# Reordering VectorE work at the start of each attention pair in a hybrid DeltaNet and attention layer

### What is the reference?

```
h = rmsnorm(x, norm_w);  proj = h @ w_in            # split into the parts below
y_a = gated_deltanet(...)                            # 8 heads of 64, chunks of 64
# forgetting attention, 8 heads of 64:
qh = rmsnorm(q, qn_w); kh = rmsnorm(k, kn_w)
c  = cumsum(log_sigmoid(f_logit + f_bias))
s  = qh @ kh.T * dh**-0.5 + c[query] - c[key], causal
o  = softmax(s) @ v
y_b = rmsnorm(o, on_w) * silu(z)
g_a, g_b = split(sigmoid(gate_logit + gate_b))
x  = x + (g_a * (y_a @ w_up_gdn) + g_b * (y_b @ w_up_fox)) @ w_out
out = rmsnorm(x, final_norm_w)
```

### What was edited?

On VectorE, low_part of the keys, out_gate and add_squares of the pair before move behind the first four row_max and spread_max; in the steps v = 2 and v = 3 the operations on z move ahead of the second row_max of the step. add_squares now stands ahead of out_gate, and the waits that count u_step follow. TensorE's fills around the third and fourth max_scores become 4 and 4 from 3 and 5. ScalarE's out_norm and VectorE's out_y of the first half move one step later. SyncE issues the first load of q and k ahead of the small load of rows.

```diff
--- before.py
+++ after.py
@@ -1399,8 +1399,8 @@
                         sp.wait_ge(fsum_mm, p + 1)
                     load_fox(fv, 2, p, v_loaded)
 
+                load_qk(0)
                 sp.dma_start(mst[0:H * NT, P:2 * P], rows_dram[2].rearrange("h (j p) -> (h j) p", p=P)).then_inc(c_rows, 16)
-                load_qk(0)
                 load_up(0)
                 load_raw(1)
                 load_v(0)
@@ -1415,7 +1415,7 @@
                     if v == 0 and p + 1 < PAIRS:
                         load_qk(p + 1)
                     if v == 0 and p:
-                        sp.wait_ge(u_step, 4 * p - 1)
+                        sp.wait_ge(u_step, 4 * p)
                         load_fox(fz, 3, p, fz_loaded)
                     if v == 4 and p:
                         store_y(p - 1, 1)
@@ -1675,7 +1675,7 @@
                             row_norms(p + 1)
                         if v == 7:
                             sum_square(2 * p)
-                        if v == 9:
+                        if v == 10:
                             out_norm(2 * p)
                     if g == STEPS + 2:
                         out_norm(2 * PAIRS - 1)
@@ -1873,7 +1873,7 @@
                 def out_y(p, h):
                     n = 2 * p + h
                     cols = half_cols(h)
-                    dve.wait_ge(u_step, 2 * n + 2 - h)
+                    dve.wait_ge(u_step, 2 * n + 2)
                     dve.wait_ge(t_act, 2 * n + 2)
                     nc.vector.tensor_tensor(u_buf[:, cols], u_buf[:, cols], fac[:, :], ALU.mult).then_inc(yb_done, 1)
 
@@ -1901,32 +1901,28 @@
                         if s == 0:
                             if p:
                                 low_part(p, 0)
-                            row_max(p, 0)
-                            row_max(p, 1)
+                            for i in range(4):
+                                row_max(p, i)
+                            spread_max(p, 0)
                             if p:
                                 low_part(p, 1)
-                                out_gate(p - 1, 1)
-                            row_max(p, 2)
-                            row_max(p, 3)
-                            spread_max(p, 0)
                         if v >= 1 and slot(v - 1)[1] and v != 6:
                             if v == 7:
                                 add_weights(p, 5)
                             add_weights(p, v - 1)
                         if 0 <= v < 4:
                             row_max(p, 4 + 2 * v)
-                            row_max(p, 5 + 2 * v)
-                            if v == 0 and p:
-                                add_squares(2 * p - 1)
                             if v == 2:
                                 dve.wait_ge(z_act, 3 * p + 1)
                                 nc.vector.tensor_scalar(fv, fv, LN_MAX, 1.0, ALU.min, ALU.add).then_inc(z_step, 1)
                             if v == 3:
                                 dve.wait_ge(z_act, 3 * p + 3)
                                 nc.vector.scalar_tensor_tensor(fz, fz, fox_nw["o"], fv, ALU.mult, ALU.mult).then_inc(z_step, 1)
-                    if g == STEPS + 1:
-                        out_gate(PAIRS - 1, 1)
-                        add_squares(2 * PAIRS - 1)
+                            row_max(p, 5 + 2 * v)
+                    if s == 0 and p and g < STEPS or g == STEPS + 1:
+                        q = min(p, PAIRS)
+                        add_squares(2 * q - 1)
+                        out_gate(q - 1, 1)
                     for u in gates_through(g - 1):
                         if u >= 2:
                             plus(u, gate[:, :])
@@ -1940,9 +1936,9 @@
                                 normalise(p + 1, 0)
                             add_squares(2 * p)
                             out_gate(p, 0)
-                        if v == 10:
-                            if p + 1 < PAIRS:
-                                normalise(p + 1, 1)
+                        if v == 10 and p + 1 < PAIRS:
+                            normalise(p + 1, 1)
+                        if v == 11:
                             out_y(p, 0)
                     if g == STEPS + 3:
                         out_y(PAIRS - 1, 1)
@@ -2192,7 +2188,7 @@
 
                 def square_sums(p, h):
                     n = 2 * p + h
-                    pe.wait_ge(u_step, 2 * n + 1 + h)
+                    pe.wait_ge(u_step, 2 * n + 1)
                     if h == 0:
                         pe.wait_ge(den_sq, 2 * p + 1)
                     elif p + 1 < PAIRS:
@@ -2240,11 +2236,11 @@
                     max_scores(p, 1)
                     if p:
                         weight_sums(p - 1, 1)
-                    fill(3)
+                    fill(4)
                     max_scores(p, 2)
                     max_scores(p, 3)
                     turn_values(p, 0)
-                    fill(5)
+                    fill(4)
                     turn_max(p, 0)
                     for v in range(4):
                         max_scores(p, 4 + 2 * v)
```

### What does the profiler show before the change?

The page is one execution under the profiler, slowest core; times in us unless marked ns, Lnnn a source line. Parts: engine busy times, 40 slices in busy tenths (PEclk is TensorE's granted clock), DMA queues, the critical chain, the costliest instruction groups (busy, mean ns, idle before and its releaser), DMA issues.

```text
span 1004.2 us, 15520 instructions
## 1 busy us (share of the span) xinstructions
PE 959.4 (96%) x6224; PEld 731.1 (73%) x6224; DVE 604.2 (60%) x949; ACT 463.8 (46%) x847; POOL 20.7 (2%) x28
## 2 busy tenths in 40 slices
PE   3899999999999999999899999999999999999997
PEld 2777787778888877777666656666665888888886
DVE  6366658799999733333268576786764342328162
ACT  7346645632555534432345655547454534234141
POOL 1000001120000000000000000000000000000000
PEclk9999999999999999999899999999989999999999
DMA  6111361139222672220362432434210622223062
GB/s 214 43 47 42 83 195 45 44 114 264 85 84 67 187 250 65 65 65 23 123 204 74 127 116 75 116 106 133 78 54 28 213 89 71 84 105 104 11 199 84
DMA packets 115039, 104.85 MB, mean 104 GB/s; under 512 B 33488, under 2 KB 95056, under 8 KB 114584
## 3 DMA queue, kind: packets, MB, share of 16 engines
q1 hardware_dynamic: 103304, 80.26, 27.5%
q10 hardware_dynamic: 10512, 19.40, 5.2%
q0 software_dynamic: 1152, 4.19, 1.2%
HBM read 76.84 MB, written 27.00 MB: 103 GB/s over the span
## 4 chain that ended last, share of the span: by engine, by line
PE 44%; DVE 3%; issue 2%; ACT 1%; DMA 1%; SPq 0%; DVEq 0%; ACTq 0%
PE pj L2046 6%; PE pj L2048 5%; PE pj L2047 5%; PE pc L2174 3%; PE pa L2147 2%; PE pa L2116 1%; PE pj L2057 1%; PE pj L2058 1%; PE pj L2059 1%; PE pb L2200 1%; PE pb L2189 1%; PE pc L2311 1%; PE pa L2311 1%; PE pj L2311 1%; PE pc L2309 1%
## 5 line engine op out<-in xcount | busy, mean ns | idle before, releaser
L143 PE MATMUL pj<-h_hi,w_hi 128*128 128x512 f32 x496 | 199.5, 402 | 4.2 <-ACT xc L492 2.4
L145 PE MATMUL pj<-h_hi,w_lo 128*128 128x512 f32 x496 | 193.7, 390 | 0.0
L144 PE MATMUL pj<-h_lo,w_hi 128*128 128x512 f32 x496 | 193.5, 390 | 0.0
L143 PEld LDWEIGHTS pj<-h_hi,w_hi 128*128 128x128 f32 x496 | 93.1, 188 | 27.6 <-issue 5.3
L2046 PE MATMUL pj<-h_hi,w_hi 128*128 128x512 f32 x256 | 107.2, 419 | 3.4 <-PEq L292 3.4
L145 PEld LDWEIGHTS pj<-h_hi,w_lo 128*128 128x128 f32 x496 | 93.1, 188 | 20.0
L144 PEld LDWEIGHTS pj<-h_lo,w_hi 128*128 128x128 f32 x496 | 93.3, 188 | 17.7
L2048 PE MATMUL pj<-h_hi,w_lo 128*128 128x512 f32 x256 | 101.9, 398 | 0.0
L2047 PE MATMUL pj<-h_lo,w_hi 128*128 128x512 f32 x256 | 101.8, 398 | 0.0
L2046 PEld LDWEIGHTS pj<-h_hi,w_hi 128*128 128x128 f32 x256 | 49.2, 192 | 25.7 <-issue 15.7
L599 ACT ACTIVATE xc<-pj 128x512 f32<-128x512 f32 x40 | 23.9, 596 | 94.7 <-PE pj L145 94.7
(11 more groups left out here) (317 smaller groups left out, 1861.1 us busy)
## 6 DMA issues: line engine op xcount, KB each, us to landing
w_raw<-in_w_in SPq DMA_DIRECT2D x48, 512.0 KB, 4.2
fox_scratch<-xc ACTq DMA_DIRECT2D x40, 256.0 KB, 2.1
qkv<-in_x SPq DMA_DIRECT2D x8, 512.0 KB, 6.7
fqk<-fox_scratch SPq DMA_DIRECT2D x8, 512.0 KB, 4.5
fa<-rows_scratch POOLq DMA_DIRECT2D x8, 512.0 KB, 5.0
rv<-fr_scratch SPq DMA_DIRECT2D x16, 256.0 KB, 4.2
m_scratch<-mst ACTq DMA_DIRECT2D x16, 256.0 KB, 3.2
ma<-m_scratch SPq DMA_DIRECT2D x8, 512.0 KB, 4.0
```

The costliest lines, as they stand in the source:

```text
L143: nc.tensor.matmul(o, w_hi[:, slot, k], h_hi[:, k, cols], start=(k == 0), stop=False)
L144: nc.tensor.matmul(o, w_hi[:, slot, k], h_lo[:, k, cols], start=False, stop=False)
L145: last = nc.tensor.matmul(o, w_lo[:, slot, k], h_hi[:, k, cols], start=False, stop=(k == KT - 1))
```

### How fast was the old version?

| | before |
|---|---|
| median of 3 runs | 1006.16 us (1006.14 to 1007.29) |
| time of the profiled execution | 1006.14 us, span 1004.2 us |
| TensorE busy in the span | 959.4 us (96%) |
| VectorE busy | 604.2 us (60%) |
| ScalarE busy | 463.8 us (46%) |
| the four attention pairs | from 520 to 775 us of the span |
| TensorE busy, 584 to 648 us (pair 1) | 61.55 of 64.00 us |
| TensorE busy, 648 to 710 us (pair 2) | 60.89 of 62.00 us |

### What was predicted before the run?

The prediction took TensorE, busy for 96% of the span, to set the end, through its standstills in the four attention pairs. It summed 7.2 - 2 + 1.5 = 6.7 us, or 1013 us, range 1008 to 1018.

### What happened to the run time?

The kernel now needs 1.3% more time.

The changed kernel took 1018.43 us (median, 1017.28 to 1020.08) against 1006.15 us: a ratio of 1.0129 with a 95% interval of 1.0112 to 1.0145, or 12.3 us slower. The profiled execution took 1018.75 us in a span of 1016.8 us.

What follows compares the result with a forecast made beforehand.

Steps and rivals of the forecast that it cites:

- Its main term: Start of pairs 1 to 3: max_scores moves about 2.4 us behind low part, add_squares and out_gate; 7.2 us in all.
- the lower clock behind the new waits: TensorE's clock, called the uncertain part: new stalls may bring their own slow stretches; no size in the sum.
- the first z operation: Ahead of the tenth row_max: 0.69 us off pair 3's 1.72 us wait, as much or less elsewhere, about 2 us back.
- the load order: Earlier load of q and k: taken as nothing.
- the stretch of low clock in pair 3 of the kernel before: After the stall at 740.65, matmuls took 0.63 us for some 6 us against 0.42 mean; about 3 us lost.
- ScalarE's later out_norm: Can hold up the next pair's high parts: 1.5 us for three pairs, an estimate without a row.
- the fills of 4 and 4: TensorE's changed fills: taken as nothing.

### Why was the prediction right in direction and too small?

The prediction was 1013 us (range 1008 to 1018) against a measured 1018.43 us: slower as forecast, but by 12.3 us instead of 6.9 us. Its main term was right. What failed were the terms that it put at nothing or got too favourable: the lower clock behind the new waits (nothing in its sum; about 3 us by an estimate from granted clocks, below), the second z operation (no term; 1.1 us net in the waits), the first z operation (2 us given back; 1.2 us measured), and the load order (nothing; a wait of 0.41 to 3.32 us, whose cost in time stays inside the noise).

**Main cause, and it was forecast.** The change moves three VectorE operations (the low part of the keys, add_squares and out_gate) behind spread_max, which cannot run before TensorE's turn_max. There they stand in front of the next row_max, and TensorE waits for that. The prediction put 2.4 us on each of three pairs. The trace shows 2.3 us on each, 7.0 us in all. With the old order of VectorE at the pair starts alone put back the kernel took 1008.41 us instead of 1018.43 us, and the three losses were gone. With the low part alone put back it took 1014.71 us, and each pair still lost 1.2 us. Before the change the low part and out_gate ran ahead of the third row_max, the first of them while TensorE made its scores, and add_squares ran behind the sixth. After it VectorE stands idle ahead of the third row_max for 3.31 us in pair 1 (some of it because TensorE ran at low clock). Work was taken out of a gap and put into a stretch in which TensorE waits for VectorE. The Trainium skill, in DVE: scalar operands, raw-bit mode, write accounting and state across instructions, section 5, Flops that outlive an instruction, says that the DVE's queue is one in-order queue. The trace agrees: the low part, ready to run since before the first row_max, started at 599.88, right behind the spread_max that stood ahead of it at 599.27.

**Missed step: the clock was named as uncertain and left out of the sum.** Behind the sixth max_scores of pair 1 TensorE of the kernel before kept its full clock. In the profile of the change with only the load order put back, matmuls of the same place ran at the lower one (1.2 instead of 2.4 GHz), so that they start 0.43 us apart instead of 0.23:

```profile
596.46 0.40 PE L2058 MATMUL pj<-ya_lo,up_hi 128*128 128x512 f32 x1
596.70 0.39 PE L2059 MATMUL pj<-ya_hi,up_lo 128*128 128x512 f32 x1
```

```profile
600.23 0.63 PE L2054 MATMUL pj<-ya_lo,up_hi 128*128 128x512 f32 x1
600.66 0.63 PE L2055 MATMUL pj<-ya_hi,up_lo 128*128 128x512 f32 x1
```

In the 12 us from the first turn_max of pairs 1 to 3 the granted clock fell to between 0.72 and 0.86 in five of nine such stretches of the three kernels that have operations moved behind spread_max, and stayed at 1.00 in all fifteen of the five kernels that don't. The whole time shows it as well: the mean granted clock was 0.9885 over 14 executions of the change, 0.9900 over 4 with the load order alone put back, 0.9907 over 6 with the low part alone put back, and 0.9939 over 10 with VectorE's order put back; the kernel before had 0.9930 over 21. (The profiled execution of the change, at 0.993, had the highest clock of the 14, so the two profiles alone show no difference.) Among those 21 the seven at 0.996 or more took 1003.9 us in the mean, and the four at 0.990 or less 1008.5 us, about 0.7 us for each 0.001. As an estimate from these figures the lower clock is about 3 us of the 12.3 us, and about 3.7 us of the 10.0 us that VectorE's order gave back. In the other direction the stretch of low clock in pair 3 of the kernel before, which the prediction put at about 3 us, was 12 matmuls that start 0.43 instead of 0.23 us apart, about 2.4 us.

**Missed step: the z operations give back 2 us.** The first of them did what was forecast in pairs 0 and 3, where the wait fell from 1.72 to 1.1 us. In pairs 1 and 2 the kernel before waited only 0.36 us in the same place, and that stayed. So 1.2 us came back and not 2. The second one had no term. Moved ahead of the last row_max, it makes VectorE wait 1.92 us in pair 2 for an exponential of ScalarE, and turn_max 1.81 us for that row_max; in pair 1 it shortens another wait of TensorE from 1.20 to 0.53 us. With the load order and VectorE's order at the pair starts put back the kernel took 1007.31 us; with this operation put back too, it took 1006.34 us, and both changes of the waits were gone. The intervals of these two times overlap, so its cost is shown in the waits and not in the time.

**Missed step: the load order was taken as nothing.** The 32 KB of rows were issued behind 1 MB of q and k, and landed 8.3 us after their issue instead of 1.9 us. TensorE had eight products of three matmuls to do until then, and waited 3.32 us in the profile of the change. With only the load order put back the kernel took 1015.87 us, 2.6 us less; with the load order alone changed on the kernel before it took 1007.35 us against 1006.71 us; both differences are inside the noise. So the wait is shown in each profile with this order (0.41 to 3.32 us), and its cost in time is not. The Trainium skill, in DMA: Bandwidth & Descriptors, section Queues, rings and completion order, says that SP has one row of rings on the DMA engines, and that each engine takes the descriptors of a ring in order. The trace agrees with the order: behind q and k the load took 6.7 to 8.3 us to land in four profiles, and 1.9 to 2.0 us ahead of them. But q and k themselves landed 3.8 and 4.8 us after their issue in the profile of the change, some 4 us before the rows, while loads of weights were under way as well; what held the rows for the rest was not tried.

**ScalarE's later out_norm: the size by luck.** The prediction put 1.5 us on it, for the high parts of three pairs. The profile of the change has 0.29 us more for the high parts, in pair 1 alone (1.36 against 1.07); the rest are waits of 0.64 us for the last weights, ahead of pair 1 and behind pair 3: 1.6 us. The two waits of about 0.64 us stand in all six profiles with the later out_norm and in neither of the two with the old place, but it was not tried by itself. Nor were the fills of 4 and 4, taken as nothing: the first turn_max of a pair waited 0.32 to 0.35 us in all four pairs of the profiles that have them, and 0.18 to 0.23 us in three of the four in those that don't, 0.7 us more in all.

Added up, 7.0 for VectorE's order, about 3 for the clock, 1.6 and 0.7 for what ScalarE and the fills may have caused, 1.1 for the second z operation, less 1.2 for the first, come to 12.2 us without the load order, against 12.3 us measured. So close a match is chance, as the clock's share alone may be off by a microsecond. The three waits for VectorE's order are shown by putting it back; the other terms are sums of waits from profiles, and an estimate.

### What carries over to other kernels?

An operation that isn't urgent is best put where its engine waits for something else anyway, and the idle time in front of the next operation in the profile shows where that is. Here, moving such operations behind one that waits for the bottleneck engine put their whole 2.33 us on that engine's path, though for half of it nobody waited for the result itself. New waits can cost more than their own length: in this kernel the granted clock fell behind them, which one profile did not show and the clocks of all executions did. And whoever moves an operation forward must look at all that it waits for, a small load ahead of large ones included, in each round of the loop and not in one.

### What was not expected of the hardware?

A load of 32 KB took 8.3 us to land behind two loads of 512 KB on the same queue, though those two had landed after 3.8 and 4.8 us. How long it held TensorE varied from 0.41 to 3.32 us between profiles of the same order, with the landing time and with the clock of the matmuls ahead of it. TensorE's granted clock also fell at different places from profile to profile: the variant with both orders put back kept 1.000 through its span, with the same wait of 3.43 us at the start of the stage behind which the kernel before ran its matmuls at 0.63 us.
